# Draining the load queue at three points of a hybrid attention and feed-forward layer

## The diff under test

Before it issues group `n` for the first gate pair, the first output-matrix pair and the first `ff2` pair, SyncE now also waits on the semaphore of the last transfer of group `n - 1`, to the full count that this transfer's landing brings. No data, slot, size or order changes.

```diff
@@ -414,6 +414,8 @@
                     sp.wait_ge(pv_ps, PAIRS)
                 elif SLOT[n] - NRAW in AFTER_LAST:
                     sp.wait_ge(pv_ps, 2 * PAIRS)
+                if n in [GN[u] for u in (("z", 0), ("out", 0), ("ff2", 0))]:
+                    sp.wait_ge(*landing(GROUPS[n - 1][-1][-1]))
                 for i, (first, width, src) in enumerate(sources(group)):
                     sp.dma_start(pair_place(SLOT[n])[:, first:first + width], src[:, 0:width]).then_inc(raw_in[SLOT[n]][i], 16)
                 if n == GN[("o", 2 * PAIRS - 1)]:
```

## The computation

```python
D_MODEL, SEQ, D_FF = 1024, 512, 4096
def hybrid_layer(x, w_in, b_gate, g_q_a, w_uq, g_kv_a, w_ukv, w_o_mla, w_o_dil,
                 w_out, ln1_g, ln1_b, w_ff1, w_ff2, ln2_g, ln2_b):
    proj = x @ w_in
    q_a, kv_a, k_r, qkv_d, gates = jnp.split(proj, SPLITS, axis=-1)
    y_a = mla_attention(q_a, kv_a, k_r, g_q_a, w_uq, g_kv_a, w_ukv) @ w_o_mla
    ...
    o_b = dilated_attention(qkv_d[:, :, 0], qkv_d[:, :, 1], qkv_d[:, :, 2])
    y_b = o_b.reshape(B, S, DIL_WIDTH) @ w_o_dil
    g = jax.nn.sigmoid(gates.reshape(B, S, N_BRANCH, D) + b_gate)
    mixed = (g[:, :, 0] * y_a + g[:, :, 1] * y_b) @ w_out
    h = layer_norm(ALPHA * x + mixed, ln1_g, ln1_b)
    f = jnp.square(jax.nn.relu(h @ w_ff1)) @ w_ff2
    return layer_norm(ALPHA * h + f, ln2_g, ln2_b)
```

## Where the time went without the edit

| | |
|---|---|
| median of 3 runs | 216.12 us (209.19 to 217.14) |
| profiled execution, its own time | 209.28 us |
| its span, slowest core (3) | 207.5 us (cores 205.6 to 207.5) |
| TensorE matmul busy | 190.2 us, 92% |
| VectorE, ScalarE busy | 69.5 us (34%), 75.0 us (36%) |
| loaded from memory | 64.09 MB, mean 310 GB/s over the span |
| share of the 16 DMA engines' span used by the load queue | 93.2% |
| granted TensorE clock, cores | 0.980 to 0.994 |

### One profiled run, no edit

The page is one execution under the profiler, slowest core; times in us unless marked ns, Lnnn a source line. Parts: engine busy times, 40 slices in busy tenths (PEclk is TensorE's granted clock), DMA queues, the critical chain, the costliest instruction groups (busy, mean ns, idle before and its releaser), DMA issues.

```text
span 207.5 us, 2653 instructions; the slowest of 8 cores (205.6 to 207.5 us)
## 1 busy us (share of the span) xinstructions
PE 190.2 (92%) x1043; PEld 109.9 (53%) x1043; DVE 69.5 (34%) x136; ACT 75.0 (36%) x145; POOL 18.6 (9%) x29
## 2 busy tenths in 40 slices
PE   5999899999999998999999989889999999985570
PEld 2789888899998657644444644333333333322120
DVE  1598475946667122644422130450000000000013
ACT  4577489467372128434244560041121120000000
POOL 1123600000550040400000000000000000000000
PEclk9999999999999999999999999999999999999996
DMA  6999999999999999999999999999999999999701
GB/s 154 262 317 313 329 347 336 290 318 335 351 313 359 340 322 345 334 338 354 330 346 322 322 355 325 333 346 330 346 344 338 333 341 335 333 349 322 253 28 51
DMA packets 12446, 64.52 MB, mean 311 GB/s; under 512 B 1545, under 2 KB 1929, under 8 KB 6290
## 3 DMA queue, kind: packets, MB, share of 16 engines
q1 hardware_dynamic: 12128, 64.20, 93.2%
q10 hardware_dynamic: 306, 0.15, 0.3%
HBM read 64.09 MB, written 0.26 MB: 310 GB/s over the span
## 4 chain that ended last, share of the span: by engine, by line
PE 64%; DMA 22%; SPq 5%; ACT 3%; DVE 3%; issue 1%; DVEq 0%
PE bank L952 28%; DMA raw_loads<-in_w 22%; PE bank L908 20%; SPq L418 4%; PE bank L1096 3%; PE bank L903 3%; PE bank L1106 2%; PE bank L1120 2%; PE bank L1162 1%; PE bank L1141 1%; ACT L575 1%; DVE weight_parts L690 1%; PE bank L1198 1%; PE bank L1049 1%; PE bank L1169 1%
## 5 line engine op out<-in xcount | busy, mean ns | idle before, releaser
L908 PE MATMUL bank<-weight_parts,x_t 128*128 128x288 f32 (+1 forms) x168 | 31.6, 344 | 0.6 <-DVE weight_parts L690 0.6
L690 DVE TENSOR_TENSOR weight_parts<-raw_loads,weight_parts 128x1024 fp32r<-128x1024 f32 (+2 forms) x25 | 27.2, 1106 | 12.8 <-ACT weight_parts L491 12.5
L908 PEld LDWEIGHTS bank<-weight_parts,x_t 128*128 128x128 f32 x168 | 28.1, 196 | 3.6 <-DVE weight_parts L690 0.9
L491 ACT ACTIVATE weight_parts<-raw_loads 128x1024 fp32r<-128x1024 f32 (+2 forms) x25 | 23.3, 942 | 8.8 <-DMA raw_loads<-in_w 3.5
L821 DVE BATCH_NORM_STATS2 bn_statistics<-bank 128x6 f32<-128x512 f32 x2 | 1.4, 698 | 67.9 <-PE bank L952 67.9
L952 PE MATMUL bank<-raw_loads,hidden_t 128*64 128x512 f32 x56 | 13.5, 601 | 5.2 <-DMA raw_loads<-in_w 5.2
L908 PE MATMUL bank<-x_t,weight_parts 128*128 128x384 f32 x96 | 18.1, 336 | 0.0
L908 PEld LDWEIGHTS bank<-x_t,weight_parts 128*128 128x128 f32 x96 | 17.1, 188 | 0.7
L952 PE MATMUL bank<-raw_loads,h_t 128*64 128x512 f32 x72 | 16.0, 593 | 0.0
L609 ACT ACTIVATE deviation<-deviation,eps 128x1 f32<-128x1 f32 x2 | 0.6, 294 | 41.3 <-DVE deviation L828 41.3
L952 PE MATMUL bank<-raw_loads,x_own 128*64 128x512 f32 x64 | 15.1, 602 | 0.0
(11 more groups left out here) (176 smaller groups left out, 239.9 us busy)
## 6 DMA issues: line engine op xcount, KB each, us to landing
raw_loads<-in_w SPq DMA_DIRECT2D x28, 1024.0 KB, 24.1
late_raw_loads_of_ring<-in_w SPq DMA_DIRECT2D x12, 1024.0 KB, 29.5
raw_loads<-in_w SPq DMA_DIRECT2D x12, 512.0 KB, 16.7
late_raw_loads_of_x<-in_w SPq DMA_DIRECT2D x4, 1024.0 KB, 24.2
raw_loads<-in_xw SPq DMA_DIRECT2D x8, 336.0 KB, 8.6
raw_loads<-in_xw SPq DMA_DIRECT2D x8, 256.0 KB, 8.5
late_raw_loads_of_values<-in_w SPq DMA_DIRECT2D x2, 1024.0 KB, 27.7
late_raw_loads_of_keys<-in_w SPq DMA_DIRECT2D x2, 1024.0 KB, 30.4
```

Of the source, the lines that this page charges most:

```text
L491: ins = nc.scalar.activation(high, src, copy)
L690: nc.vector.tensor_tensor(dst, src, high.bitcast(F32), ALU.subtract).then_inc(signal, 1)
L908: ins = nc.tensor.matmul(out_, stationary(s), moving(m), start=first and n == 0, stop=last and n == 2)
```

## A guess before measuring

The prediction took the load stream as the bound, with TensorE, 92% busy, having slack. Three drains, each about 2 us of turn-round plus a tail, cost about 7 us: 209.3 + 7 is about 216 us, range 211.5 to 221.5.

## Timing with the edit

The edit cost 5.6% of the run time.

The kernel became slower: 221.69 us median of 4 runs (220.27 to 225.75). The ratio to the kernel before is 1.056, 95% interval 1.046 to 1.067. Some runs of every kernel had cores at a lower granted clock and took longer; the comparisons here and in the experiments leave them out, and so the ratio compares 220.27 and 221.05 with 209.19 and 208.57, which is 11.8 us more, while the medians (221.69 and 212.66 in the paired measurement) mix them in. The forecast was 216 us, 6.7 above the profiled run before, with a range up to 221.5: the median lies 0.2 us above that range, and the two runs that the ratio uses lie in its upper end.

A forecast was written before the change was run, and what follows sets the result against it.

The forecast's parts named there:

- the stream sets the end: Whole kernel: loads keep all 16 DMA engines busy at 341 and 337 GB/s, with only a short TensorE tail after them.
- a drain's standing time is not the loss: At the three waits: what is in flight still moves at full rate, so nothing ahead of the drain is lost.
- TensorE would not starve at a drain: At the three waits: loads ahead land when they did, and slots free by then refill the queue at once.
- each lost microsecond appears at the end: Whole kernel: a microsecond of standing stream is one at the end, unless something gives it back.
- the term for each drain: At each of three waits: about 2 + 0.5 us at the low end, 2 + 1.2 us at the high end.
- the turn-round: At each wait: from last landing through wait and issue to the next load's first bytes, about 2 us.
- its other small transfer: One of the two smallest transfers cited for an idle queue: 3.8 us from issue to landing.
- the tail: End of each drain: engines finish unevenly, 256 GB/s instead of 337 over 5 us, 1.2 us; 0.5 at the low end.
- the discount for the tails: At the three drains: some of the tail would have been paid at the end anyway; three drains cost about 7 us.
- the way to a smaller loss: Eight cores share memory rate, drains don't coincide, lent share returns: little over 1 us left, 210.5 us; within 2%: 0.22.

## Looking back

### Why the direction was right and the size too small

**The cause of the outcome.** The kernel is bound by its stream of 64 MB from memory: all DMA engines are busy from 12 us on, at 337 to 341 GB/s in the middle and late stages. The change makes SyncE wait three times until nothing is in flight (a "drain"). From the last landing to full rate again takes some us, and nothing later gives them back. With the wait at the gates alone the cores' mean span rose by 3.2 us, with three by 9.4 and with six by 17.9, on a straight line of 3.0 to 3.2 us for each; with the same three waits placed so that about 3 MB stay in flight it rose by 0.0, although SyncE still stood for 37.2 of 66.7 us (core 5). With 1 MB left in flight it stood for 56.9 us, and the mean span rose by 2.1 us. What costs is the dry queue, not the waiting. The time of the slowest core rose more, by 11.8 us, as the two cores of a pair (0 and 1, 2 and 3, and so on) also end apart.

**Right: what bounds, and what is exposed.** The prediction held that the stream sets the end, that a drain's standing time is not the loss, that TensorE would not starve at a drain, and that each lost microsecond appears at the end. TensorE was busy 5.00 of 5.00 us in each of the three dips on core 6, and the one drain at the gates, far ahead of any wait of TensorE, cost 3.6 us in time.

**Mis-sized: the price of one drain.** The step that failed is the term for each drain. The prediction took 2.0 us for the turn-round (from the last landing to the next bytes), the issue-to-landing time of a 64 KB store, although its other small transfer had taken 3.8 us. With 0.5 to 1.2 us for the tail that made 2.5 to 3.2 us; the 0.5 stood on no row, and the sum then took only 2.3 for each drain, 7 us in all, since some of the tail "would have been paid at the end anyway". Measured, a drain cost 3.1 us on the mean of the cores and 3.9 us in the time of the slowest one, 11.8 us in all. Core 6 in the first drain, windows with the DMA share and GB/s last, and SyncE's next issue:

```profile
45.00:46.00 1.00, 1.00 (x7) 0.92 (x6) 0.93 (x1) 0.91 (x2) 0.00 (x0) 1.00 0.68 262
46.00:47.00 1.00, 1.00 (x8) 1.00 (x7) 1.00 (x2) 0.19 (x1) 0.00 (x0) 1.00 0.20 82
47.00:48.00 1.00, 1.00 (x10) 0.97 (x9) 0.45 (x1) 0.00 (x0) 0.00 (x0) 1.00 0.04 16
48.00:49.00 1.00, 1.00 (x11) 0.91 (x10) 0.14 (x1) 0.86 (x2) 0.00 (x0) 1.00 0.00 0
49.00:50.00 1.00, 1.00 (x7) 0.95 (x6) 1.00 (x2) 0.98 (x3) 0.00 (x0) 1.00 0.06 8
50.00:51.00 1.00, 1.00 (x8) 1.00 (x7) 0.76 (x2) 0.97 (x2) 0.00 (x0) 1.00 0.79 172
```
```profile
48.31 9.69 SPq L420 DMA_DIRECT2D raw_loads<-in_w  x8
```

Three pieces follow each other. The tail: from 45 to 47 us the rate is 262 and then 82 GB/s, as engines run out one after the other. The last landing is seen at 48.31 us, over 1 us after nearly all traffic has ended and some 0.8 us after the last packets. Then the restart: the issue at 48.31 us brings no traffic to speak of before some 49.8 us, and 172 GB/s in the microsecond after 50. Against 337 GB/s the tail loses 1.0 us, the three microseconds of hardly any traffic 2.9 us, and the ramp 0.5 us: 6 - (262 + 82 + 16 + 0 + 8 + 172)/337 = 4.4 us on this core, and 2.4 on the best (core 7). So on core 6 the tail was inside the predicted 0.5 to 1.2 us; the gap, 2.9 us where 2.0 had been put, and the ramp, put at nothing, were not. The mean of the eight cores' rates in the stretches around the three drains (42 to 54, 82 to 97, 148 to 164 us) was 241, 274 and 280 GB/s against 332, 341 and 336 in the same stretches of the kernel before: 12 x (1 - 241/332) = 3.3 us, 15 x (1 - 274/341) = 2.9 us and 16 x (1 - 280/336) = 2.7 us, 8.9 in sum, beside the 9.4 us by which the cores' mean span rose. The 2.0 us of a small store stood for too little, and the discount for the tails has no support: in the cores' mean span three drains cost about three times what one does.

The Trainium skill, page "DMA: Bandwidth & Descriptors", section "Anatomy of one DMA — SWDGE (gpsimd) path", gives about 2.0 us of fixed cost for a transfer that GpSimd issues, most of it until the last byte is confirmed. The loads here are issued by SyncE, so its size need not be the same. The trace agrees in kind, with over 1 us between the end of nearly all traffic and the seen landing; a drained queue cost more here, 3.1 us, since the tail and the ramp stand beside it.

**Missed: the slowest core pays more than the mean.** The prediction knew shared memory only as the way to a smaller loss, with little over 1 us left in all. The traces do show a standing core's share being lent: a core runs at 400 GB/s and more while its partner stands, where each of the two gets about 340 while both stream. It did not bring the loss near 1 us. Cores 0 and 1 in the third drain:

```profile
152.00:153.00 1.00, 1.00 (x6) 0.29 (x4) 0.00 (x0) 0.00 (x0) 0.00 (x0) 1.00 1.08 451
153.00:154.00 1.00, 1.00 (x8) 0.29 (x4) 0.00 (x0) 0.00 (x0) 0.00 (x0) 1.00 0.95 401
...
157.00:158.00 1.00, 1.00 (x6) 0.29 (x4) 0.00 (x0) 0.00 (x0) 0.00 (x0) 1.00 0.00 0
158.00:159.00 1.00, 1.00 (x8) 0.32 (x6) 0.00 (x0) 0.25 (x1) 0.00 (x0) 1.00 0.00 0
```
```profile
152.00:153.00 1.00, 1.00 (x8) 0.31 (x6) 0.00 (x0) 0.26 (x1) 0.00 (x0) 1.00 0.08 33
153.00:154.00 1.00, 1.00 (x6) 0.29 (x4) 0.00 (x0) 0.00 (x0) 0.00 (x0) 1.00 0.00 0
...
157.00:158.00 1.00, 1.00 (x8) 0.34 (x6) 0.00 (x0) 0.00 (x0) 0.00 (x0) 1.00 0.94 369
158.00:159.00 1.00, 1.00 (x6) 0.29 (x4) 0.00 (x0) 0.00 (x0) 0.00 (x0) 1.00 1.02 426
```

Core 1 (the second fence) drains and restarts first, and is at 369 and 426 GB/s while core 0 stands. The page "HBM Reference" of the Trainium skill, section "Specifications (TRN2)", says that the two cores of a domain share its bandwidth and that one alone goes beyond its share; the trace agrees, with 401 to 451 GB/s against 340.

The partners take turns in the drains, yet don't come out even: in the first drain of each pair the core that issued 0.4 to 0.7 us before its partner (47.75 against 48.43 us for cores 1 and 0) was also the one with the shorter span in the end. Core 1 stayed ahead and gained at each drain: it issued 0.7, 2.3 and 3.9 us before core 0. By the rates in the same three stretches core 0 lost 4.5, 3.8 and 3.0 us, and core 1 only 1.9, 1.8 and 1.5, while their spans rose by 12.0 and 6.3 us. With three drains the partners end 4.9 us apart on the mean, against 1.0 before, and half of that growth, 2.0 us, falls on the slower one. The mean span of the slower partners so rose by 11.3 us (207.2 to 218.5), beside the 11.8 us measured in time. Of the 4.8 us by which the prediction's 7 us fell short, about half is thus the price of a drain on the mean, and half the slower core. Why the later core loses more than it is lent is not settled. In the third drain the later core of each pair took about 2 us from its issue to traffic and the earlier one about 0.9, but no run here let one core of a pair drain alone, so the cause of the difference between partners stays open.

### What to carry to other kernels

Where a stream from memory bounds the kernel, count every point at which nothing is in flight: here each cost about 3.1 us on the mean and 3.6 to 3.9 us for the slowest core, at the gates, where TensorE waited for nothing, as well, and a wait was free where the queue kept enough behind it. Here 1 MB (3.1 us of stream) covered about three quarters of the mean loss (2.1 of 9.4 us were left) and some 3 MB all of it. Price a dry queue by the tail, the confirmation of the last load, the restart and the ramp, not by the latency of one small transfer.

### What was not expected of the hardware

- Two cores that run the same program and share memory nearly evenly (1.0 us apart at the end) came 2.1, 4.9 and 7.2 us apart with one, three and six drains; in the trace with three drains the core of each pair that drained second ended later, and the metric counts the slowest core.
- With one 1 MB group left in flight the stream still fell to 171, 46 and 205 GB/s in three successive microseconds, although 1 MB is 3.1 us of stream at 341 GB/s.
